# Loading the experts' second weights through GpSimd's DMA queue instead of SyncE's

**Profile.** One profiled execution on the slowest core, in us unless ns is written; L12 is line 12 of the kernel. 1 busy time (PEld: TensorE's weight loads), 2 busy tenths in 40 slices (PEclk: granted clock), 3 DMA queues, 4 the chain that ended last, 5 costly groups with the idle time before them and its releaser, 6 DMA issues.

```text
span 4212.2 us, 54305 instructions
## 1 busy us (share of the span) xinstructions
PE 3740.3 (89%) x20193; PEld 3087.0 (73%) x20193; DVE 2943.1 (70%) x4781; ACT 1714.2 (41%) x2499; POOL 581.1 (14%) x574
## 2 busy tenths in 40 slices
PE   7799988887899779679999998999978699999997
PEld 4568766346777575569999996877757599997776
DVE  3446883124568867548999997989976589956665
ACT  2235762122357522223344462333332345654443
POOL 0000000000000017000222233444414000110000
PEclk9799999776899989889999999999989799999999
DMA  6356985431579720115778799999941266778784
GB/s 194 102 177 211 328 308 156 142 106 37 179 227 330 270 73 3 35 51 177 223 265 268 243 330 349 383 375 388 390 163 39 70 207 230 250 255 277 264 275 167
DMA packets 377799, 897.02 MB, mean 213 GB/s; under 512 B 32928, under 2 KB 172752, under 8 KB 372160
## 3 DMA queue, kind: packets, MB, share of 16 engines
q1 hardware_dynamic: 319424, 664.65, 47.1%
q0 software_dynamic: 54944, 224.81, 14.9%
q10 hardware_dynamic: 3168, 4.07, 0.3%
HBM read 808.49 MB, written 84.93 MB: 212 GB/s over the span
## 4 chain that ended last, share of the span: by engine, by line
PE 53%; DVE 29%; DMA 10%; ACT 5%; issue 3%; ACTq 0%; DVEq 0%; SPq 0%; POOLq 0%
PE bank L666 41%; DVE split_lo L1344 10%; PE bank L763 5%; DMA weight<-in_moe_gate_up 4%; DMA weight<-in_peer_v 4%; ACT split_hi L2295 3%; PE bank L1139 2%; PE bank L717 2%; DVE arena L2159 1%; DVE arena L2051 1%; PE bank L726 1%; DVE rounded L2215 1%; DVE arena L2045 1%; DVE arena L2047 1%; DVE arena L1848 1%
## 5 line engine op out<-in xcount | busy, mean ns | idle before, releaser
L1344 DVE TENSOR_TENSOR split_lo<-weight,split_hi 128x1024 fp32r<-128x1024 f32 x1002 | 1206.2, 1216 | 462.1 <-ACT split_hi L2295 458.9
L2295 ACT ACTIVATE split_hi<-weight 128x1024 fp32r<-128x1024 f32 x1002 | 1049.2, 1055 | 868.8 <-PE bank L666 648.9
L666 PE MATMUL bank<-split_hi,rounded 128*128 128x512 f32 x3200 | 1029.1, 395 | 36.8 <-DVE rounded L2215 29.9
L666 PE MATMUL bank<-x_cols_hi,split_hi 128*128 128x256 f32 (+2 forms) x2400 | 766.6, 319 | 42.8 <-DVE split_lo L1344 35.0
L666 PE MATMUL bank<-x_cols_lo,split_hi 128*128 128x256 f32 (+2 forms) x2400 | 756.3, 315 | 0.0
L666 PEld LDWEIGHTS bank<-split_hi,rounded 128*128 128x128 f32 x3200 | 603.5, 189 | 208.1 <-DVE rounded L2215 73.4
L666 PE MATMUL bank<-x_cols_hi,split_lo 128*128 128x256 f32 (+2 forms) x2400 | 755.3, 315 | 0.0
L666 PE MATMUL bank<-split_lo,rounded 128*128 128x512 f32 x1600 | 627.0, 392 | 0.0
L666 PE MATMUL bank<-split_hi,x_cols_hi 128*128 128x512 f32 (+4 forms) x1296 | 452.7, 349 | 68.7 <-DVE split_lo L1344 63.8
L666 PEld LDWEIGHTS bank<-x_cols_hi,split_hi 128*128 128x128 f32 x2400 | 466.3, 194 | 51.5 <-issue 36.6
L666 PEld LDWEIGHTS bank<-x_cols_lo,split_hi 128*128 128x128 f32 x2400 | 465.9, 194 | 5.2
(11 more groups left out here) (342 smaller groups left out, 3963.8 us busy)
## 6 DMA issues: line engine op xcount, KB each, us to landing
weight<-in_moe_gate_up SPq DMA_DIRECT2D x256, 512.0 KB, 4.8
weight<-in_peer_u_t SPq DMA_DIRECT2D x256, 512.0 KB, 4.2
weight<-in_peer_v SPq DMA_DIRECT2D x256, 512.0 KB, 7.5
weight<-in_moe_w_down SPq DMA_DIRECT2D x128, 512.0 KB, 5.2
weight<-in_w_mod SPq DMA_DIRECT2D x96, 512.0 KB, 4.4
act_both<-arena POOLq DMA_DIRECT2D x64, 384.0 KB, 5.8
weights_both<-arena POOLq DMA_DIRECT2D x24, 1024.0 KB, 8.2
arena<-weights_both SPq DMA_DIRECT2D x16, 1536.0 KB, 17.7
```

The lines of the kernel that those rows point to most:

```text
L666: said = tensor.matmul(o, lhsT, rhs, start=(first and i == 0), stop=(last and i == len(pairs) - 1))
L1344: vector.tensor_tensor(lo, w, hi.bitcast(F32), ALU.subtract).then_inc(*V.mark(("split", tile)))
L2295: scalar.activation(parts_of(tile)[0], shaped(weight_of(tile), tiles[i][1]), ACT.Copy).then_inc(*S.mark(("split_hi", tile)))
```

**Starting point.**

| | before |
|---|---|
| median of 3 runs | 4213.49 us |
| the profiled execution | 4213.51 us, span 4212.2 us |
| TensorE (PE) busy | 3740.3 us, 89% |
| VectorE (DVE) busy | 2943.1 us, 70% |
| ScalarE (ACT) busy | 1714.2 us, 41% |
| GpSimd (POOL) busy | 581.1 us, 14% |
| moved by DMA | 897.02 MB, mean 213 GB/s |
| the split's high part on ScalarE, L2295 | 1002 times, 1055 ns each |
| the split's low part on VectorE, L1344 | 1002 times, 1216 ns each |
| queue q1 (SyncE's) | 664.65 MB, 47.1% of 16 engines' span |
| queue q0 (GpSimd's) | 224.81 MB, 14.9% |

**Reference program.**

```python
def hier_moe(x, w_rg, b_rg, w_re, b_re, w_gate, w_up, w_down):
    ...
    y = jnp.zeros_like(xt)
    for gi in range(MOE_GROUPS):
        e0 = gi * MOE_EPG
        wg = jnp.where(g_sel[:, None] == gi, w_grp, 0.0).astype(x.dtype)
        hg = (jax.nn.silu(jnp.einsum('td,edf->tef', xt, w_gate[e0:e0 + MOE_EPG]))
              * jnp.einsum('td,edf->tef', xt, w_up[e0:e0 + MOE_EPG]))
        y = y + jnp.einsum('tef,efd->td', hg * wg[..., None], w_down[e0:e0 + MOE_EPG])
    return y.reshape(B, S, D)
```

**Modification.** The down tiles of both layers are issued by GpSimd. It reads the groups' order into registers of its own, waits for the same split as SyncE did, and signals a semaphore of its own for each buffer. SyncE skips the down tiles and keeps all other loads. The small vectors behind the first layer's `ln2 0 b` are now loaded after the down tiles of that layer have been issued.

```diff
-        load_vectors("ln2 1 b")
+        def load_down(layer):
+
+            gpsimd.wait_ge(*after("order", layer))
+            groups = {(layer, r): gpsimd.value_load(me.order_i[0:1, r:r + 1], min_val=0, max_val=MOE_G - 1) for r in range(MOE_G)}
+            for i, (tile, moves, _) in enumerate(loads):
+                if tile[0:2] == ("moe_down", layer):
+                    gpsimd.wait_ge(*after("split", loads[i - WEIGHTS][0]))
+                    said = events.note(f"down_loaded{i % WEIGHTS}", 16, ("loaded", tile))
+                    for source, place in moves:
+                        rows = None if isinstance(gpsimd, Counting) else source(groups)
+                        gpsimd.dma_start(place(weights[i % WEIGHTS]), rows).then_inc(said[0], 16)
+
+        for layer in range(DEPTH):
+            load_vectors(f"ln2 {layer} b")
+            load_down(layer)
         attend("both0", "moe1")
@@ sync_program
+            if tile[0] == "moe_down":
+                continue
             if i >= WEIGHTS:
                 old, _, was_split = loads[i - WEIGHTS]
                 sync.wait_ge(*after("split" if was_split else "weight_used", old))
             for source, place in moves:
                 said = events.note(f"weight_loaded{i % WEIGHTS}", 16, ("loaded", tile))
-                if tile[0] in ("moe_gu", "moe_down"):
+                if tile[0] == "moe_gu":
                     source = None if isinstance(sync, Counting) else source(groups)
                 sync.dma_start(place(weights[i % WEIGHTS]), source).then_inc(said[0], 16)
```

**Predicted.** Weight transfers through a loop of five buffers bound two stretches of the expert layers, TensorE the layers elsewhere. +8 us for later down tiles and -14 us for two queues gave about -5 us with the rest: 4209 us, range 4190 to 4234.

**After the run.** Change in run time: +2.1%.

The kernel got slower by 2.1%, 87 us: 4300.86 us (median of 4 runs, 4295.89 to 4302.30) against 4213.88 us (median of 4 too); the ratio is 1.0207, with an interval of 1.0191 to 1.0222. The forecast was 4209 us, range 4190 to 4234.

What follows compares the result with a forecast made beforehand.

Steps and rivals of the forecast that it cites:

- The change removes no wait, and a down tile lands about 0.25 us later: Experts' transfer-bound stretches, 400 to 620 and 1200 to 1440 us: GpSimd's slower issue delays 92 or so down tiles, +8 us.
- Down tiles are only 4% of the chain, so a third of their delay reaches the end.: Chain of waits, 500 to 620 us: down 4% against gate_up 44%, so perhaps a third of 23 us counts, +8 us.
- Two queues together move 381 GB/s, one 326, so 14 us are gained.: Experts' bound stretches: with both queues at work, 0.3 us of each of 46 rounds of six tiles goes, -14 us.
- The strongest way to the other side: Bound stretches: queues share DMA engines, next gate_up tile 0.5 us later, down delay on top, 4240 us; slower by over 0.2%: 0.28.

**Why the prediction was wrong.**

**The main cause.** The slowdown is for the most part made of transfers of GpSimd's queue that a transfer of SyncE's queue follows at a short distance. All weight tiles go through a ring of five buffers in a fixed order; a round of it has two down tiles and then four gate_up tiles. GpSimd issued the second down tile of a pair 0.65 us after the split that frees its buffer, where SyncE had taken 0.17. SyncE's next gate_up tile kept its own time and so came 0.68 us behind the down tile instead of 1.65. On 4.25 of the 16 DMA engines in the mean that down tile ended over 2 us after its first engine ("late engines" below), it landed after 7.04 us instead of 5.37, and as all splits go in one order it held up both queues. The 42 rounds (21 in a layer) that the transfers pace became longer, 11.24 us in the mean instead of 9.47, which makes some 75 us; the nine rounds before them in each layer kept their length (153 us together, 154 in the first layer after the change). Shown by taking the distance away: with SyncE's next tile held back to 1.49 us, all else as after the change, the late engines went (0.21), the landing was 4.95 us, and the kernel's ratio to the kernel before fell from 1.0207 to 1.0070. That is 58 of the 87 us (0.0137 of 4214), with a wait more than after the change. With one down tile of each pair alone on GpSimd's queue, and its follower at 0.67 us, the ratio was still 1.0175 or 1.0168. The late answer alone, with SyncE issuing all tiles and only the down tiles 0.48 us later, costs 20 us (ratio 1.0048). The two are not a strict sum: the held-back kernel keeps 30 us, which holds the late answer and its own added wait.

**"The change removes no wait, and a down tile lands about 0.25 us later": the step that failed.** This term took a down tile's delay to be the longer issue alone, and it left out what a transfer on the other queue does to the landing. Measured, the second down tile of a pair took 1.67 us longer from issue to landing (7.04 us instead of 5.37), on top of an issue that began 0.48 us later. The term was +8 us; the change cost 87. Its 0.25 us was the difference of two durations of issues (583 ns, read from a store of GpSimd's, and 333 ns on SyncE; the down tiles' own issues took 527 ns on GpSimd). Even for the lateness alone that is the wrong quantity: GpSimd's issue begins 0.65 us after the split's end, SyncE's 0.17, and in the first layer's slack part (290 to 400 us) a down tile's first packet starts 1.25 us after GpSimd's issue and 0.98 us after ScalarE's (medians of seven). Lateness alone cost 20 us.

**"Down tiles are only 4% of the chain, so a third of their delay reaches the end."** This weighting failed as well: a paced round became about 1.8 us longer where its second down tile took 1.67 us longer to land, so nearly all of the delay reached the end. The share in a chain says which wait came last at the old timings. In a ring of five buffers with a fixed order any tile that is late enough comes last: down tiles went from 4.0% to 60.2% of the chain.

**"Two queues together move 381 GB/s, one 326, so 14 us are gained."** The gain did not come in any kernel. With the down tiles on ScalarE's queue, two queues and no late answer, the transfer-paced stretch moved 322 GB/s (before: 326) and the ratio was 1.0005. The 381 GB/s belong to a later stage (2600 to 3000 us) where other loads of both queues are under way beside the ring's, and a 512 KB weight tile takes 12.0 us to land; in the experts five buffers of 512 KB are all that can be under way, and a second queue adds none. That this is the reason is argued and not tried. The Trainium skill, page "DMA: Bandwidth & Descriptors", section "Issuing engines are not separate DMA queues", says that queues of several engines run on the same 16 DMA engines and save only the time of issuing. The run with the down tiles on ScalarE's queue agrees: 322 against 326 GB/s.

**"The strongest way to the other side: a gate_up tile lands 0.5 us later in 46 rounds, 4240 us."** The right neighbourhood, the wrong victim and the wrong size, and its 4240 us lay outside the stated range, which ended at 4234. Gate_up tiles did land later (6.1 us after 5.0), but the chain ran through the down tile that they share the engines with, and it lost 1.67 us (7.04 - 5.37). The layers took 36.7 and 38.2 us longer, and the round around 520 us went from 9.1 to 11.1 us between its second down tiles (523.17 to 532.28 before, 524.25 to 535.38 after).

**What happens on the late engines.** The packets of one round after the change, GB/s in steps of half a microsecond, each packet counted where it ends, from the trace (second down tile issued at 513.25, gate_up at 513.92; seven of 16 engines were late):

```
from us          514.5 515.0 515.5 516.0 516.5 517.0 517.5 518.0 518.5 519.0 519.5
GpSimd's queue     385   205   205   270   197    41    66    90    82    98    16
SyncE's queue        0     0     0     0   123   221   287   221   131   238   352
```

Between 515.0 and 516.5 the engines move only 205 to 270 GB/s for GpSimd although nothing else runs, and from 515.0 to 516.0 only 9 of its packets are under way at a time in the mean, where it was 16 before: part of the engines stand idle between the first down tile and the second. SyncE's packets start at about 516.4, and from 517.0 to 519.5 the rest of the down tile runs beside them at 41 to 98 GB/s. From 517.5 on 3.3 to 3.8 packets of the down tile are under way at a time, about half of the seven late engines. The page "DMA: Bandwidth & Descriptors" of the Trainium skill, section "Queues, rings and completion order", says that a DMA engine takes turns between the queues that have work for it; the last part of the picture agrees with it, 66 to 98 GB/s of GpSimd's beside 131 to 287 of SyncE's from 517.5 to 519.5.

SyncE's tile does not simply overtake, because it starts late itself. Where its queue was idle, its first packet began 2.54 us after the issue if a down tile had been issued less than 1 us before (39 tiles of both layers), and 0.92 us after it if that was 2 to 3 us before (53 tiles). Why some engines get to the down tile so late when a follower is near, and why the follower's packets wait too, no run shows. Nor is it settled whether GpSimd's queue alone is open to it: of the down tiles on ScalarE's queue only four had a follower at 0.3 to 0.9 us, and these too landed late, after 6.3 to 7.3 us.

**What was ruled out.** Two queues as such: ratio 1.0005 with ScalarE issuing the down tiles at once. VectorE keeping GpSimd from preparing its transfers, and GpSimd's transfers being slow in themselves: with all expert tiles on GpSimd's queue, VectorE busy for 180.43 of 220 us, hardly an engine was late (0.1 of 16) and the ratio was 1.0075, well under 1.0207. A close follower in the same queue: with SyncE issuing all tiles, 18 second down tiles had a follower at 0.6 to 0.9 us, and they landed after 5.32 us with 0.39 late engines. Two of GpSimd's transfers in a row: with only one down tile of each pair on its queue the ratios were 1.0175 (the second) and 1.0168 (the first).

**What to carry to other kernels.**

Here, splitting an ordered stream of loads over two queues gained nothing while a ring of five buffers limited what was in flight, and a follower on the other queue, issued some 0.7 us behind, delayed the transfer that was needed first by 1.67 us. So before such a split, look at the distance between the issues on the two queues. Price a change of the issuing engine by its answer after the wait (from the end of what releases it to the issue) and by when the first packets start, not by the duration of the issue. And a small share in the chain of waits is no discount for a stream that is consumed in order: ask how much slack that tile has before it is the last to come.

**What the runs showed of the hardware that was not expected.**

- A transfer does not land on all DMA engines alike. With a close follower on another queue 4.25 of 16 engines ended over 2 us after the first, and half of the engines had finished after 3.9 us (the eighth signal, in the median). The median landing of all down tiles, 4.6 us, showed nothing of it: it fell from 5.2.
- Holding SyncE's follower back from 0.68 to 1.49 us made the kernel 1.3% faster. The follower suffers too: its own first packet came 2.54 us after its issue close behind a down tile of GpSimd's, and 0.92 us where that lay 2 to 3 us back.
- GpSimd's issue begins 0.65 us after the split's end and SyncE's 0.17. The semaphore is not what takes the time: a small column that waits for the same split began 0.06 us after it. Three small columns written one after another by GpSimd made SyncE's issue just as late (0.63 to 0.65 us), one column only 0.32 to 0.34.
